# Matmuls on constants in the pauses of TensorE, in a two-layer decoder trunk on eight cores

## The chip, the cores and the metric

The kernel runs on the 8 cores of one Trainium2 chip, each core with its own engines: TensorE (PE, and PEld for its weight loads), VectorE (DVE), ScalarE (ACT), GpSimd (POOL) and SyncE (SP), which issues the transfers. The cores exchange nothing. The time of a run is that of its slowest core, in microseconds (us).

## The reference, cut to what matters

The input is x, 1024 tokens of 1024 channels, fp32. Two layers of the trunk are computed, each a token mixer and a squared-ReLU MLP with 4096 hidden channels, both ahead of a residual add and behind an RMSNorm; a last norm follows.

```python
h = x
h = h + fox_attention(rmsnorm(h, l0_norm_mix), l0_fox_w_qkv, l0_fox_w_f, l0_fox_b_f, l0_fox_w_o)
h = h + jnp.square(jax.nn.relu(rmsnorm(h, l0_norm_mlp) @ l0_mlp_w1)) @ l0_mlp_w2
h = h + pool_mixer(rmsnorm(h, l1_norm_mix), l1_pool_w, l1_pool_scale)
h = h + jnp.square(jax.nn.relu(rmsnorm(h, l1_norm_mlp) @ l1_mlp_w1)) @ l1_mlp_w2
return rmsnorm(h, final_norm)
```

`fox_attention` is causal softmax attention with 16 heads of 64 and a forget-gate bias that accumulates over the tokens. `pool_mixer` splits the channels into four groups of 256; for each it takes the trailing mean over 2, 4, 8 or 16 tokens minus the token, then a 256 by 256 matrix and a scale per channel.

## The kernel before, in words

A core owns 128 tokens and computes them to the end. It computes keys and values of all tokens that it may need itself, so each core reads the whole transposed x and all weights. Products need more than the 11 or so bits of TensorE's fast fp32r type, so each operand is split in a high and a low fp32r part, and a product is three matmuls: high by high, low by high, high by low. ACT makes the high parts, DVE the low ones. Weights come as units of 128 by 1024 fp32 (512 KB) in the order of the table `UNITS`; SP loads them into rings of buffers as TensorE releases these.

The program of each engine is an order written out by hand, with waits on semaphores. TensorE runs strictly in that order. The stages that the change touches are two:

1. **The first tiles** (lines 1288 to 1318). Values of the first four heads and the gate logits of all 1024 tokens are accumulated over 8 rows of x, a row being 128 channels (`k` 0 to 7). Eight banks of PSUM hold one tile of 128 tokens each. Row 0 comes in three pieces of columns (`X_PIECES`): tokens 512 to 767 (tiles 4 and 5), 768 to 1023 (tiles 6 and 7), then 0 to 511 (tiles 0 to 3). Each piece waits for the parts of x and of the weights `w_vg`. Behind row 0, TensorE waits for row 1 (`vg_lo_done`, then `xg_lo`), and then does 24 matmuls of 272 columns in each of the rows 1 to 7. In row 7, behind the second tile, stand 16 records of narrow matmuls that sum squares (line 1316).
2. **The pool stage** (lines 1404 to 1440 and 1522 to 1534). `pool_product(g)` multiplies by the 256 by 256 matrices (lines 1417 to 1419) into banks 0 to 3. `pool_windows(j)`, for j from 0 to 7, applies the window means as a matmul with a band matrix, four matmuls each (lines 1435 to 1438), into banks 4 to 7. The bands carry the norm's factor, so they are ready only when DVE and ACT have computed it. DVE then adds the result to the residual (line 1088), turns out `z_lo` of a later group (lines 1044, 1045) and `mlp_in_parts` (line 1080). Window j + 4 stands four steps ahead of the three groups of the second MLP's up product that use part j (`WINDOWS_AHEAD`, lines 1483 to 1485, 512 columns each).

GpSimd fills `ones` first of all (line 454) and then zeroes other buffers. `band`, of 128 by 512 fp32, is loaded early and is read by ACT and DVE in the pool stage.

Of the kernel before, what the change touches and what calls it, by code (L numbers as in the profile page):

```python
# [24 lines left out]
F32 = mybir.dt.float32  # L25
# [7 lines left out]
P = 128  # L33
# [13 lines left out]
HALF = 512  # L47
VQ = 256
VG = VQ + HEADS
# [3 lines left out]
FIRST_PIECES = len(X_PIECES) - KD + 1  # L53
# [29 lines left out]
POOL_EARLY = 1  # L83
POOL_BEFORE_STAT = 2
WINDOWS_AHEAD = 4

FIRST_LIMIT = 8
FIRST_AHEAD = 2
# [34 lines left out]
def build(nc, weights, w_vg, x_t, x_own, b_f, gains, pool_scale, key_cols, mask, tri_in, ident_in, band_in, band_halo_in,  # L123
          gain_out, out):
    ctx = ExitStack()
    with ctx:
        def sem(name):
            return ctx.enter_context(nc.semaphore(name))
# [4 lines left out]
        def at(name, shape, dt, off):  # L133
            return nc.alloc_sbuf_tensor_at(name, shape, dt, offset=base + off)
# [4 lines left out]
        ones = at("ones", [P, P], F32, 1024)  # L139
# [4 lines left out]
        band = at("window_band", [P, len(WINDOWS) * OWN], F32, 4512)  # L144
# [30 lines left out]
        vg_lo = at("w_vg_lo", [P, KD * VG], F32R, RA)  # L175
        vg_hi = at("w_vg_hi", [P, KD * VG], F32R, RA + 4 * KD * VG)
# [10 lines left out]
        SC = HT + 4608  # L187
# [6 lines left out]
        q_half = at("q_half", [P, QN], F32, SC + 8640)  # L194
        q_f32 = at("q_f32", [P, QN], F32, SC + 9216)
        diag = at("rstd_diagonals", [P, 2 * P], F32, SC)


        h_t = at("h_parts", [P, KD * Q2], F32R, HT)
# [41 lines left out]
        def bank(b, n=HALF):  # L241
            return ps[:, b * HALF:b * HALF + n]

        ident_s, mask_s, gains_s, bf_s, tri_s = (sem(n) for n in ("ident_in", "mask_in", "gains_in", "bf_in", "tri_in"))
        keys_s, pscale_s, band_s, band_halo_s, xr_s, gout_s = (sem(n) for n in (
            "keys_in", "pscale_in", "band_in", "band_halo_in", "residual_in", "gain_row_in"))
        x_in = [sem(f"x_in{i}") for i in range(len(X_PIECES))]
        vg_in = [sem(f"w_vg_in{i}") for i in range(KD)]
        vg_hi_done, vg_lo_done = sem("w_vg_hi"), sem("w_vg_lo")
        w_in_a = [sem(f"w_in_a{i}") for i in range(RING_A)]  # L250
        w_in_b = [sem(f"w_in_b{i}") for i in range(RING_B)]
        w_hi, w_lo, dn0_used, up1_used, dn1_used = (sem(n) for n in ("w_hi", "w_lo", "dn0_used", "up1_used", "dn1_used"))
        consts_ready, q_zeroed, e_zeroed = sem("consts_ready"), sem("q_zeroed"), sem("e_zeroed")
        xg_hi, xg_lo, sq_done, sq_added = sem("xg_hi"), sem("xg_lo"), sem("sq_done"), sem("sq_added")
        stat_full, ms_done, rt_done, newton, rstd_done = (sem(n) for n in ("stat_full", "ms_done", "rt_done", "newton",
                                                                            "rstd_done"))
# [195 lines left out]
        @block.gpsimd  # L452
        def _(gp):
            gp.memset(ones[:, :], 1.0).then_inc(consts_ready, 1)
            for i in range(2):
                gp.memset(q_hi[i][:, :].bitcast(F32), 0.0).then_inc(q_zeroed, 1)
                gp.memset(q_lo[i][:, :].bitcast(F32), 0.0).then_inc(q_zeroed, 1)
            gp.memset(gate_e[:, 0:HEADS], 0.0).then_inc(e_zeroed, 1)

            for p in range(PAIRS):  # L460

                gp.wait_ge(max_step, 3 * p + 3)
                gp.partition_all_reduce(max_all[:, :], max_tmp[p % 2][:, 0:Q2], P, bass.bass_isa.ReduceOp.max).then_inc(max_done, 1)


            n = KD * QN
            gp.wait_ge(x1_step, 2 * KD)
            gp.wait_ge(up_full, 4)
            gp.tensor_tensor(sq_r[:, :], xr[:, :], xr[:, :], ALU.mult).then_inc(sq1_step, 1)
            for step in range(3):  # L470
                n //= 2
                gp.wait_ge(sq1_step, step + 1)
                gp.tensor_tensor(sq_r[:, 0:n], sq_r[:, 0:n], sq_r[:, n:2 * n], ALU.add).then_inc(sq1_step, 1)

            gp.wait_ge(hid_lo, NF // 2)
            gp.wait_ge(inv1_step, 2)
            for g in range(len(WINDOWS)):
                gp.memset(z_stack[g][:, :].bitcast(F32), 0.0).then_inc(stacks_zeroed, 1)

            for j in range(1, KD - 1):  # L480
                if j == 1:
                    gp.wait_ge(sq2_done, 1)
                else:
                    gp.wait_ge(sq2_added, j - 1)
                gp.wait_ge(sq2_done, j + 1)
                gp.tensor_tensor(sq_r[:, 0:QN], sq_r[:, 0:QN], sq_r[:, j * QN:(j + 1) * QN], ALU.add).then_inc(sq2_added, 1)
            gp.wait_ge(dn0_full, KD)
            gp.memset(band_stack[:, :].bitcast(F32), 0.0).then_inc(stacks_zeroed, 1)
# [657 lines left out]
        def _(pe):  # L1146
            xg_hi_t = lambda k, c0, n: xg[:, k * T + c0:k * T + c0 + n]
            xg_lo_t = lambda k, c0, n: xg[:, (KD + k) * T + c0:(KD + k) * T + c0 + n]
# [136 lines left out]
                return mm if first else wide()  # L1285


            pe.wait_ge(consts_ready, 1)
            for n, (_, c0, c1) in enumerate(X_PIECES[:FIRST_PIECES]):

                tiles = range(c0 // P, c1 // P)
                pe.wait_ge(vg_hi_done, 1)
                pe.wait_ge(xg_hi, n + 1)
                for t in tiles:
                    pe.matmul(bank(t, VG), xg_hi_t(0, t * P, P), vg_hi[:, 0:VG], start=True, stop=False)
                pe.wait_ge(xg_lo, n + 1)
                for t in tiles:
                    pe.matmul(bank(t, VG), xg_lo_t(0, t * P, P), vg_hi[:, 0:VG], start=False, stop=False)
                pe.wait_ge(vg_lo_done, 1)
                for t in tiles:  # L1300
                    pe.matmul(bank(t, VG), xg_hi_t(0, t * P, P), vg_lo[:, 0:VG], start=False, stop=False)
            for k in range(1, KD):
                pe.wait_ge(vg_lo_done, k + 1)
                c = slice(k * VG, (k + 1) * VG)
# [117 lines left out]
            def pool_windows(j):  # L1422

                g = j // 2
                out_p = pooled_psum(j)
                halo_p = out_p[:, 0:HALO]
                own, halo = slice(g * OWN, (g + 1) * OWN), slice(g * HALO, (g + 1) * HALO)
                z, zh = slice(j * P, (j + 1) * P), slice(j % 2 * P, (j % 2 + 1) * P)
                pe.wait_ge(z_lo_done, 2 * g + 2)
                pe.wait_ge(z_twice_done, g + 1)  # L1430
                pe.wait_ge(band_hi_done, 3)
                pe.wait_ge(band_lo_done, 2 if g < 2 else 3)
                if j >= 4:
                    pe.wait_ge(x3_done, j - 3)
                pe.matmul(out_p, z_hi[:, z], band_hi[:, own], start=True, stop=False)
                pe.matmul(halo_p, z_stack[g][:, zh], band_stack[:, halo], start=False, stop=False)
                pe.matmul(out_p, z_hi[:, z], band_lo[:, own], start=False, stop=False)
                pe.matmul(out_p, z_lo[:, z], band_hi[:, own], start=False, stop=True).then_inc(pooled, 1)
# [84 lines left out]


            for j in range(KD + WINDOWS_AHEAD):
                if j < KD:
                    pool_windows(j)
                if j >= WINDOWS_AHEAD:
                    k = j - WINDOWS_AHEAD
                    pe.wait_ge(m_lo, k + 1)  # L1530
                    for c in range(FIRST_GROUPS):
                        if k == 0:
                            pe.wait_ge(z_lo_done, 2 * c + 2)
                        up_group(c, k)
# [101 lines left out]
```

## Time and profile before

| | |
|---|---|
| median of 3 runs | 537.3 us (536.12, 537.3, 598.43) |
| profiled execution | 537.99 us, span of its slowest core 536.2 us |
| other cores of that execution | 532.7 to 536.0 us |
| TensorE busy | 512.7 us, 96% of the span |
| VectorE, ScalarE busy | 397.2 us (74%), 358.9 us (67%) |
| chain that ended last | TensorE 76%, VectorE 15%, ScalarE 4%, transfers 2% |

The page names the share of time in which an engine had an instruction under way. A matmul's record is longer than the distance to the next one, since they are pipelined; the rate of TensorE is read from the distance of starts. The granted clock is a share of 2.4 GHz: 0.50 is the lower of its two levels, 1.2 GHz. The execution's own time is 1.8 us above the span of its slowest core.

### The profile page before, as it was taken

The page shows a single profiled execution, that of the slowest core. Times are in us where ns is not written, and L with a number is a line of the kernel's source. Part 1 is how long each engine was busy: PE and PEld are TensorE (multiplying, and loading weights), DVE is VectorE, ACT ScalarE, POOL GpSimd, SP SyncE. Part 2 cuts the span into 40 slices and gives each one's busy share as a digit, 9 for nine tenths or more (in the row PEclk, how much of TensorE's full clock was granted, in tenths as well). Part 3 has the DMA queues.
Part 4 walks back from the last instruction along what each step waited for, and adds up shares of the span by engine and source line. Part 5 has one row for each costly group of instructions (what it writes and reads, how often), then busy time and mean ns, then how long its engine had stood idle before and what let it go on. Part 6 is the DMA issues. An engine that isn't in the chain of part 4 may idle for free.

```text
span 536.2 us, 8481 instructions; the slowest of 8 cores (532.7 to 536.2 us)
## 1 busy us (share of the span) xinstructions
PE 512.7 (96%) x3400; PEld 475.0 (89%) x3400; DVE 397.2 (74%) x542; ACT 358.9 (67%) x609; POOL 23.5 (4%) x33
## 2 busy tenths in 40 slices
PE   4998979999999999999999999999999999999994
PEld 4997858999998999889999999999999878888883
DVE  2975385886178842887869799996777869798883
ACT  6936675952558436569446879893654669898761
POOL 1000101000000000000000050000000000000000
PEclk9999988999999999999999999999999989999998
DMA  8802411120221102213069999979878299999951
GB/s 204 286 23 97 157 45 40 39 79 1 80 78 40 41 0 79 79 40 118 2 184 314 344 356 294 289 219 314 261 266 275 81 304 286 325 339 339 313 198 39
DMA packets 27430, 92.11 MB, mean 172 GB/s; under 512 B 3584, under 2 KB 5120, under 8 KB 27392
## 3 DMA queue, kind: packets, MB, share of 16 engines
q1 hardware_dynamic: 27104, 91.42, 52.6%
q8 instruction: 27, 0.44, 0.4%
q10 hardware_dynamic: 288, 0.16, 0.1%
q14 instruction: 11, 0.09, 0.1%
HBM read 91.04 MB, written 0.52 MB: 171 GB/s over the span
## 4 chain that ended last, share of the span: by engine, by line
PE 76%; DVE 15%; ACT 4%; DMA 2%; issue 2%; SPq 0%; DVEq 0%; ACTq 0%
PE acc L1281 10%; DVE w_lob L789 8%; PE acc L1199 4%; PE acc L1200 4%; PE acc L1201 4%; PE acc L1181 4%; PE acc L1180 4%; PE acc L1179 4%; PE acc L1284 4%; PE acc L1483 3%; PE acc L1484 3%; PE acc L1485 3%; PE acc L1518 3%; PE acc L1516 3%; PE acc L1517 3%
## 5 line engine op out<-in xcount | busy, mean ns | idle before, releaser
L789 DVE TENSOR_TENSOR w_lob<-w_rawb,w_hib 128x1024 fp32r<-128x1024 f32 x138 | 164.1, 1231 | 11.7 <-ACT w_hib L506 11.2
L506 ACT ACTIVATE w_hib<-w_rawb 128x1024 fp32r<-128x1024 f32 x138 | 137.8, 1048 | 4.8 <-DMA w_rawb<-in_weights 4.7
L1281 PE MATMUL acc<-h_parts,w_hib 128*128 128x288 f32 x256 | 62.9, 336 | 0.8 <-DVE act_sb L1026 0.8
L1281 PE MATMUL acc<-hidden_parts,w_hib 128*128 128x288 f32 x256 | 63.0, 340 | 0.0
L1284 PE MATMUL acc<-hidden_parts,w_lob 128*128 128x144 f32 x256 | 58.0, 232 | 0.0
L598 ACT ACTIVATE logit<-acc,neg_decay_cols,key_scale 128x144 f32<-128x144 f32 x128 | 50.2, 485 | 10.4 <-PE acc L1256 4.6
L1284 PE MATMUL acc<-h_parts,w_lob 128*128 128x144 f32 x256 | 55.1, 235 | 0.6 <-DVE h_parts L1012 0.6
L1179 PE MATMUL acc<-w_hia,x_gain_parts 128*128 128x256 f32 x192 | 54.5, 284 | 0.0
L1181 PE MATMUL acc<-w_loa,x_gain_parts 128*128 128x256 f32 x192 | 54.3, 283 | 0.0
L1180 PE MATMUL acc<-w_hia,x_gain_parts 128*128 128x256 f32 x192 | 54.3, 283 | 0.0
L1199 PE MATMUL acc<-x_gain_parts,w_hia 128*128 128x512 f32 x128 | 50.9, 397 | 1.7 <-DVE w_loa L789 1.1
L1200 PE MATMUL acc<-x_gain_parts,w_hia 128*128 128x512 f32 x128 | 50.8, 397 | 0.0
L1201 PE MATMUL acc<-x_gain_parts,w_loa 128*128 128x512 f32 x128 | 50.5, 395 | 0.0
L1284 PEld LDWEIGHTS acc<-hidden_parts,w_lob 128*128 128x128 f32 x256 | 48.5, 191 | 0.2 <-DVE hidden_parts L1017 0.2
L1281 PEld LDWEIGHTS acc<-hidden_parts,w_hib 128*128 128x128 f32 x256 | 47.9, 189 | 0.0
L1284 PEld LDWEIGHTS acc<-h_parts,w_lob 128*128 128x128 f32 x256 | 47.0, 190 | 0.8 <-DVE h_parts L1012 0.8
L1281 PEld LDWEIGHTS acc<-h_parts,w_hib 128*128 128x128 f32 x256 | 46.1, 189 | 1.0 <-issue 1.0
L521 ACT ACTIVATE v_hi<-acc,rstd_col 128x256 fp32r<-128x256 f32 x32 | 14.3, 473 | 36.7 <-PE acc L1181 35.1
L1180 PEld LDWEIGHTS acc<-w_hia,x_gain_parts 128*128 128x128 f32 x192 | 36.8, 192 | 0.1
L1179 PEld LDWEIGHTS acc<-w_hia,x_gain_parts 128*128 128x128 f32 x192 | 36.8, 192 | 0.1
L1181 PEld LDWEIGHTS acc<-w_loa,x_gain_parts 128*128 128x128 f32 x192 | 36.8, 192 | 0.0
L929 DVE TENSOR_TENSOR max_tmp<-logit 128x1152 f32<-128x1152 f32 x8 | 10.9, 1358 | 33.5 <-ACT logit L598 33.5
(205 smaller groups left out, 1209.0 us busy)
## 6 DMA issues: line engine op xcount, KB each, us to landing
w_rawb<-in_weights SPq DMA_DIRECT2D x138, 512.0 KB, 8.1
w_rawa<-in_weights SPq DMA_DIRECT2D x22, 512.0 KB, 3.4
x_stage<-in_x_t SPq DMA_DIRECT2D x7, 512.0 KB, 10.9
w_vg_raw<-in_w_vg SPq DMA_DIRECT2D x7, 136.0 KB, 10.5
residual<-in_x_own SPq DMA_DIRECT2D x1, 576.0 KB, 4.6
gain_row<-in_gain_out SPq DMA_DIRECT2D x1, 512.0 KB, 9.1
out<-y_nat SPq DMA_DIRECT2D x2, 256.0 KB, 2.4
mask_f<-in_mask SPq DMA_DIRECT2D x1, 288.0 KB, 12.3
```

The costliest lines, as they stand in the source:

```text
L506: act.activation(hi[:, :], raw[:, :], ACT.Copy).then_inc(w_hi, 1)
L598: act.activation(lg[:, t * Q2 + half * QN:t * Q2 + (half + 1) * QN], ps[:, c0:c0 + QN], ACT.Identity, bias=ncol[:, t * HEADS + 2 * p + hal ...
L789: dve.tensor_tensor(lo[:, :], raw[:, :], hi[:, :].bitcast(F32), ALU.subtract).then_inc(w_lo, 1)
L1179: pe.matmul(dst, xg_hi_t(k, t * P, P), hi[:, c], start=(k == 0), stop=False)
L1180: pe.matmul(dst, xg_lo_t(k, t * P, P), hi[:, c], start=False, stop=False)
L1181: mm = pe.matmul(dst, xg_hi_t(k, t * P, P), lo[:, c], start=False, stop=(k == KD - 1))
L1199: pe.matmul(bank(proj_bank(n)), hi[:, w], xg_hi_t(k, c * HALF, HALF), start=(k == 0), stop=False)
L1200: pe.matmul(bank(proj_bank(n)), hi[:, w], xg_lo_t(k, c * HALF, HALF), start=False, stop=False)
L1201: mm = pe.matmul(bank(proj_bank(n)), lo[:, w], xg_hi_t(k, c * HALF, HALF), start=False, stop=(k == KD - 1))
L1281: wide = lambda: pe.matmul(dst[:, 0:Q2], hi[:, w], src[:, k * Q2:(k + 1) * Q2], start=first, stop=last)
L1284: mm = pe.matmul(dst[:, 0:QN], lo[:, w], src[:, k * Q2:k * Q2 + QN], start=False, stop=False)
L1483: pe.matmul(bank(c % 4), x_hi, hi[:, w], start=(k == 0), stop=False)
```

## The change

`idle(b, n, src)` issues n matmuls with `ones` as weights and 512 columns of `src`, plain fp32, into bank b with start and stop both set; nobody reads the result, and the next user of the bank overwrites it. They stand

- ahead of the first tile: four on a new buffer of ones, `idle_operand`, which GpSimd fills behind `ones` (a new wait of TensorE on `idle_ready`),
- behind piece 1 of row 0: one,
- in piece 2 of row 0, ahead of its last tile: four. The tiles 0 to 2 of the piece are now finished, and then tile 3, where all four tiles stood together,
- ahead of the first pool window: two on `band`; and behind `pool_windows(4)`, ahead of the first up product of the second MLP: two more.

```diff
+IDLE_FIRST, IDLE_PIECE, IDLE_ROW, IDLE_POOL = 4, 1, 4, 2
...
+        idle_in = at("idle_operand", [P, HALF], F32, SC + 1024)
...
             gp.memset(ones[:, :], 1.0).then_inc(consts_ready, 1)
+            gp.memset(idle_in[:, :], 1.0).then_inc(idle_ready, 1)
...
+            def idle(b, n, src):
+
+                for _ in range(n):
+                    pe.matmul(bank(b), ones[:, :], src[:, :], start=True, stop=True)
+
             pe.wait_ge(consts_ready, 1)
+            pe.wait_ge(idle_ready, 1)
+            idle(3, IDLE_FIRST, idle_in)
...
+                if n == 1:
+                    first_row(range(c0 // P, c1 // P))
+                    idle(3, IDLE_PIECE, idle_in)
+                elif n == FIRST_PIECES - 1:
+                    first_row(range(c0 // P, c1 // P - 1))
+                    idle(3, IDLE_ROW, idle_in)
+                    first_row([c1 // P - 1])
+                else:
+                    first_row(range(c0 // P, c1 // P))
...
             for j in range(KD + WINDOWS_AHEAD):
+                if j == 0:
+                    pe.wait_ge(band_s, 16)
+                    idle(7, IDLE_POOL, band)
                 if j < KD:
                     pool_windows(j)
+                if j == WINDOWS_AHEAD:
+                    idle(0, IDLE_POOL, band)
```

`first_row(tiles)` is the body of the loop of before: the three groups of matmuls with their waits, for the tiles given.

TensorE at the start of its program, row 0 of x, before:

```order
L1295 MATMUL acc<-w_vg_hi,x_gain_parts 128x272 x2
L1298 MATMUL acc<-w_vg_hi,x_gain_parts 128x272 x2
L1301 MATMUL acc<-w_vg_lo,x_gain_parts 128x272 x2
L1295 MATMUL acc<-w_vg_hi,x_gain_parts 128x272 x2
L1298 MATMUL acc<-w_vg_hi,x_gain_parts 128x272 x2
L1301 MATMUL acc<-w_vg_lo,x_gain_parts 128x272 x2
L1295 MATMUL acc<-w_vg_hi,x_gain_parts 128x272 x4
L1298 MATMUL acc<-w_vg_hi,x_gain_parts 128x272 x4
L1301 MATMUL acc<-w_vg_lo,x_gain_parts 128x272 x4
```

The same place in the changed kernel, from behind the four matmuls that now open the program:

```order
L1313 MATMUL acc<-w_vg_lo,x_gain_parts 128x272 x2
L1296 MATMUL acc<-idle_operand,ones 128x512
L1307 MATMUL acc<-w_vg_hi,x_gain_parts 128x272 x3
L1310 MATMUL acc<-w_vg_hi,x_gain_parts 128x272 x3
L1313 MATMUL acc<-w_vg_lo,x_gain_parts 128x272 x3
L1296 MATMUL acc<-idle_operand,ones 128x512 x4
L1307 MATMUL acc<-w_vg_hi,x_gain_parts 128x272
L1310 MATMUL acc<-w_vg_hi,x_gain_parts 128x272
L1313 MATMUL acc<-w_vg_lo,x_gain_parts 128x272
```

Nothing of the work has left row 0; its last tile now stands behind the four matmuls on constants, and row 1 behind that tile.

TensorE from the last pool window ahead of the second MLP to its first up product, before (the name in brackets is what the instruction waits for):

```order
L1436 MATMUL acc<-window_band_halo_parts,pool_z_halo_parts_141 128x16
L1437 MATMUL acc<-window_band_lo,pool_z_hi 128x128
L1438 MATMUL acc<-window_band_hi,pool_z_lo 128x128
L1483 MATMUL acc<-w_hib_190,mlp_in_parts 128x512 [waits w_lo,z_lo_done,m_lo]
```

and in the changed kernel:

```order
L1458 MATMUL acc<-window_band_halo_parts,pool_z_halo_parts_142 128x16
L1459 MATMUL acc<-window_band_lo,pool_z_hi 128x128
L1460 MATMUL acc<-window_band_hi,pool_z_lo 128x128
L1296 MATMUL acc<-window_band,ones 128x512 x2
L1505 MATMUL acc<-w_hib_191,mlp_in_parts 128x512 [waits w_lo,z_lo_done,m_lo]
```

The two matmuls on the band stand ahead of the wait for `m_lo`, and the two others ahead of the first window in the same way. On VectorE, ScalarE and SyncE no instruction is moved; GpSimd has the one memset more.

## Rows read from the trace of the kernel before

**Rows 1.** Cores: span and mean granted clock of three of the eight

```profile
core 0: 536.2 us, clock 0.983
core 4: 536.0 us, clock 0.987
...
core 6: 534.2 us, clock 0.986
```

**Rows 2.** Timeline, TensorE, core 0: start us, us, line, shape, count, [idle <- releaser]

```profile
5.52 0.79 PE L1295 MATMUL acc<-w_vg_hi,x_gain_parts 128*128 128x272 f32 x2 [5.52 <-ACT w_vg_hi L555]
...
9.73 0.66 PE L1301 MATMUL acc<-w_vg_lo,x_gain_parts 128*128 128x272 f32 x4
12.16 0.39 PE L1307 MATMUL acc<-w_vg_hi,x_gain_parts 128*128 128x272 f32 x1 [1.77 <-DVE w_vg_lo L845]
...
14.06 0.43 PE L1307 MATMUL acc<-w_vg_hi,x_gain_parts 128*128 128x272 f32 x1
14.29 0.43 PE L1308 MATMUL acc<-w_vg_hi,x_gain_parts 128*128 128x272 f32 x1
...
16.68 0.29 PE L1309 MATMUL acc<-w_vg_lo,x_gain_parts 128*128 128x272 f32 x1
16.81 0.29 PE L1307 MATMUL acc<-w_vg_hi,x_gain_parts 128*128 128x272 f32 x1
```

**Rows 3.** Windows, core 0: us; busy of PE, PEld, DVE, ACT, POOL; granted clock; DMA; GB/s

```profile
12.00:13.00 1.00, 0.84 (x5) 0.84 (x6) 0.11 (x1) 0.96 (x1) 0.00 (x0) 0.78 0.84 263
...
15.00:16.00 1.00, 1.00 (x6) 1.00 (x6) 1.00 (x1) 1.00 (x2) 0.00 (x0) 0.52 1.00 360
```

**Rows 4.** Timeline, VectorE, core 0, first tiles

```profile
14.43 0.43 DVE L845 TENSOR_TENSOR w_vg_lo<-w_vg_raw,w_vg_hi 128x272 fp32r<-128x272 f32 x1
```

**Rows 5.** Line 1307, min/median/max ns, first and last start us: cores 0, then 6

```profile
L1307 PE MATMUL acc<-w_vg_hi,x_gain_parts x56: 283/288/428, 12.2 to 36.3; 128*128 128x272 f32 x56
...
L1307 PE MATMUL acc<-w_vg_hi,x_gain_parts x56: 282/288/428, 11.7 to 35.0; 128*128 128x272 f32 x56
```

**Rows 6.** Timeline, TensorE, core 0: plain fp32 matmuls, two records each

```profile
42.91 0.59 PE L1323 MATMUL acc<-rstd_diagonals,ones 128*128 128x256 f32 x2
...
85.60 0.65 PE L1232 MATMUL acc<-sum_tmp,ones 128*128 128x288 f32 x2
```

**Rows 7.** Groups by line and shape: mean ns of one record

```profile
L1232 PE MATMUL acc<-sum_tmp,ones 128*128 128x288 f32 x16 | 5.2, 405 | 0.0
...
L1323 PE MATMUL acc<-rstd_diagonals,ones 128*128 128x256 f32 x2 | 0.6, 378 | 0.0
```

**Rows 8.** Timeline, GpSimd, core 0, the first memsets

```profile
0.73 0.20 POOL L454 MEMSET ones<- 128x128 f32 x1 [0.29 <-POOLq L1630]
0.87 0.34 POOL L456 MEMSET q_hi<- 128x288 f32 x1
```

**Rows 9.** Timeline, TensorE, core 0, pool stage

```profile
427.64 0.28 PE L1419 MATMUL acc<-w_lob,pool_in_parts 128*16 128x256 f32 x1
428.60 0.30 PE L1435 MATMUL acc<-window_band_hi,pool_z_hi 128*128 128x128 f32 x1 [0.67 <-ACT window_band_hi L722]
...
430.90 0.28 PE L1438 MATMUL acc<-window_band_hi,pool_z_lo 128*128 128x128 f32 x1
432.06 0.52 PE L1483 MATMUL acc<-w_hib,mlp_in_parts 128*128 128x512 f32 x1 [0.88 <-DVE mlp_in_parts L1080]
...
435.79 0.24 PE L1435 MATMUL acc<-window_band_hi,pool_z_hi 128*128 128x128 f32 x1
```

**Rows 10.** Windows, core 0 (two rows), then core 1 (two rows), pool stage

```profile
432.00:433.00 1.00, 0.94 (x3) 0.81 (x4) 1.00 (x5) 0.70 (x3) 0.00 (x0) 0.70 0.76 188
...
435.00:436.00 1.00, 1.00 (x6) 0.80 (x4) 0.00 (x0) 0.00 (x0) 0.00 (x0) 0.60 1.01 414
...
427.00:428.00 1.00, 0.14 (x2) 0.00 (x0) 0.94 (x4) 0.68 (x3) 0.00 (x0) 0.61 0.99 283
...
434.00:435.00 1.00, 1.00 (x5) 0.82 (x5) 0.76 (x1) 0.95 (x2) 0.00 (x0) 0.98 0.00 0
```

More of the change, by code:

```diff
@@ L253, in build @@
         consts_ready, q_zeroed, e_zeroed = sem("consts_ready"), sem("q_zeroed"), sem("e_zeroed")
+        idle_ready = sem("idle_ready")
         xg_hi, xg_lo, sq_done, sq_added = sem("xg_hi"), sem("xg_lo"), sem("sq_done"), sem("sq_added")
@@ L1285, in token_step, with first_row @@
                 return mm if first else wide()
+            def idle(b, n, src):
+                for _ in range(n):
+                    pe.matmul(bank(b), ones[:, :], src[:, :], start=True, stop=True)
             pe.wait_ge(consts_ready, 1)
+            pe.wait_ge(idle_ready, 1)
+            idle(3, IDLE_FIRST, idle_in)
             for n, (_, c0, c1) in enumerate(X_PIECES[:FIRST_PIECES]):
[L1291 to L1301, printed above, removed]
+                def first_row(tiles):
+                    pe.wait_ge(vg_hi_done, 1)
+                    pe.wait_ge(xg_hi, n + 1)
+                    for t in tiles:
+                        pe.matmul(bank(t, VG), xg_hi_t(0, t * P, P), vg_hi[:, 0:VG], start=True, stop=False)
+                    pe.wait_ge(xg_lo, n + 1)
+                    for t in tiles:
+                        pe.matmul(bank(t, VG), xg_lo_t(0, t * P, P), vg_hi[:, 0:VG], start=False, stop=False)
+                    pe.wait_ge(vg_lo_done, 1)
+                    for t in tiles:
+                        pe.matmul(bank(t, VG), xg_hi_t(0, t * P, P), vg_lo[:, 0:VG], start=False, stop=False)
+                if n == 1:
[7 more added lines that the diff above has]
+                    first_row(range(c0 // P, c1 // P))
             for k in range(1, KD):
```

## The prediction

> **What bounds the kernel now.** I read the page first: TensorE is busy in 96% of the span and holds 76% of the chain that ended last, so a microsecond that TensorE loses in a stretch where it never waits is a microsecond of the core. Then the list of cores [rows 1]: the run ends with core 0, core 4 is 0.2 us behind it, core 6 follows 2 us earlier. Then TensorE in order of time, and its granted clock in windows of 1 us, at the places where the change puts matmuls.
>
> *First tiles.* Row 0 of x is 24 matmuls from 5.52 us on; after it TensorE stands for 1.77 us until row 1 of x is there, at 12.16 [rows 2]. In window 12 to 13 the granted clock falls, and in 15 to 16 it is still 0.52 [rows 3]: shares of 0.78 and 0.52 put the fall at 12.56 and the rise at 15.96. While it is low, starts of 272-column matmuls are 0.227 us apart (14.06 and 14.29), afterwards 0.126 us (16.68 and 16.81) [rows 2]. The column reads 1.00 in the first microseconds, but the starts there are 0.227 us apart too until about 9.1, so TensorE begins the program at the lower level. Rows 1 to 7 of x then follow without a wait: row 2 begins at 16.81 [rows 2], though its inputs were done by 14.86 [rows 4]. Whatever shifts row 1's end shifts all that follows. The last start of line 1307 is 36.3 on core 0 and 35.0 on core 6, where the fall did not come [rows 5]; it came on two cores, 0 and 4, the two slowest.
>
> *Pool stage.* TensorE stands 0.67 us ahead of the first window and 0.88 us ahead of the first up product, at 432.06 [rows 9]. The clock is low from 432.40 to 435.80 on core 0, and from about 427.4 to 434.0 on core 1 [rows 10]. The pauses wait for ScalarE and VectorE (norm factor, band, `z_lo`, `mlp_in_parts`), not for TensorE's rate.
>
> **What an added matmul costs.** No row has a plain fp32 matmul of 512 columns. The nearest: two records of 288 columns take 0.65 us together, one 0.405, so the second starts 0.245 us after the first; with 256 columns 0.59 less 0.378, or 0.212 us [rows 6, 7]. That is 0.83 to 0.85 ns a column and record, at the higher level, against 0.44 for fp32r. An added matmul is two records of 512 columns: 2 x 512 x 0.84 ns = 0.86 us, and 1.71 us at the lower level. It is near both rows (same type, same weights), so I hold the price within 10%. The Trainium skill (FP8 and Floating Point Precision, TensorE Precision Notes) counts four passes for true fp32, and the rows agree (0.84 x 2 ns a column is four cycles at 2.4 GHz). Another page of it speaks for a lower price; that is the second rival.
>
> **The change part by part**, on core 0.
>
> 1. *Memset and first wait.* `ones` is done at 0.93, the new memset of 512 columns takes about 0.53 us (0.20 for 128 columns, 0.34 for 288) [rows 8], so TensorE starts near 1.5 us. The memsets behind it move by 0.5 us and are needed tens of microseconds later: nothing.
> 2. *Four matmuls first.* All at the lower level they would take 6.8 us and end at 8.3. The clock rises on the way: in the kernel before it rose 3.6 us after TensorE began on core 0. With a rise after 4.2 us, 2.5 of the four are done by then, the rest takes 1.3 us: end at 7.0. Bounds 6.3 (rise after 2.8 us) and 8.3 (no rise). Row 0 could have begun at 5.52, so it starts 1.5 us late (0.8 to 2.8).
> 3. *Row 0 with five more.* 24 x 0.126 = 3.0 us at the higher level, plus 5 x 0.86 = 4.3 us: it ends at 7.0 + 7.3 = 14.3 (13.6 to 15.6). Its third piece waits for nothing, since its inputs were in by 9.73 [rows 2] and the tiles now reach it about then. The pause of 1.77 us covers less than half of these 4.3 us and of the late start.
> 4. *Row 1* then runs from 14.3 at the higher level, 24 x 0.126 = 3.0 us, to 17.3. Before it ended at 16.81: **0.5 us lost on core 0** (-0.2 to +1.8), the clock's 1.7 us already given back. On a core that had no fall, row 1 began earlier, at 11.7 on core 6 [rows 5], and ran at the higher level, so there **2.0 to 2.6 us are lost**. Inputs of later rows are ready long before; nothing takes this back, and all stages behind follow TensorE.
> 5. *Two ahead of the windows.* The last product's record starts at 427.64, the array is free at 427.76; two at 0.86 end at 429.48, where the first window started at 428.60: 0.88 us late. The windows feed VectorE (line 1088, then `z_lo`, then line 1080), so `m_lo` comes 0.88 us late too, at 432.9.
> 6. *Two ahead of the first up product.* `pool_windows(4)` ends near 431.0 + 0.88 = 431.9; two end at 433.6. `m_lo` has been there since 432.9, so the first up product starts at 433.6 instead of 432.06: 1.54 us late.
> 7. *The clock in the pool stage* stays up, as TensorE now works through both pauses. The nine up products from 432.06 to 435.79 took 3.73 us; at the higher level, nine of 0.227 us, 2.04. So 1.69 us come back against 1.54: **0.15 us won on core 0**. On core 1 the low stretch is 6.6 us instead of 3.4, so up to 1.6 us more come back; I take 1.2, as some of it is windows with few columns.
>
> Sum on core 0: 536.2 + 0.5 - 0.15 = 536.6. Core 6: 534.2 + 2.5 - 0.15 = 536.6. Core 4: 536.0 + 0.4 - 1.3 = 535.1; the rest near 534. Slowest core 536.6, and 1.8 us more for the execution: 538.4, against 537.99 for the profiled one. That execution lies 0.7 us above the median of the runs shown, so I forecast **537.8 us**, with a range of its own of 536.3 to 539.4.
>
> The Trainium skill (TensorE: Matmul & The Clock Gate, Why this matters for your kernels) warns of idle gaps of TensorE that are longer than any of these pauses. By it the clock would not have fallen at all, and the change would give nothing back, 3.4 us more on core 0. The trace disagrees, so it gets no chance here: the clock fell behind a pause of 1.77 us, and in the pool stage behind one of 0.88.
>
> **The rivals.**
>
> - *The constants keep no clock up (slower).* The place is the second pause of the pool stage: if the clock still falls at 432.4 there, the two matmuls ahead of the first up product cost 3.4 us instead of 1.7, and the up products stay as slow as they were. One core in eight is enough, and the point from which it decides is a share of 0.50 ahead of 433.6. Against it: the windows' stretch is filled on both sides now. For it: between the fillings lie 2.3 us of windows of 16 and 128 columns, and core 1's clock fell already in the pause behind them [rows 10]. Fallen after the filling: 537.99 + 0.5 + 1.5 = 540.0; ahead of it 541.7.
> - *An added matmul costs half (faster).* Then the first four take 4 x 0.86 = 3.4 us at the lower level and end at 4.9, ahead of the first tile; row 0 with 5 x 0.43 takes 5.2 us and ends at 10.7, ahead of row 1's inputs at 12.1; the two in each pool pause take 0.86 us and fit it to 0.02 us. Nothing is delayed, core 0 gains 1.7 + 1.7, core 6 gains 1.7: slowest 532.8, time 534.6. For it: no row has 512 columns. Against it: both fp32 shapes in the trace. The Trainium skill (Perfetto Trace Analysis, Engine Utilization) halves the array's output rate for FP32_LOW_HIGH; if that held for the whole matmul, 512 columns would be 0.43 us, and this rival is what it would give. The rows here show the half rate for each of two records.
> - *The draw of the cores decides.* Where the clock falls varies from core to core in one execution (0 and 4 here in the first tiles, cores differ again in the pool stage). If none of the executions that count had a fall in the first tiles on its slowest core, the loss of 2.0 to 2.6 us stands in full against 0.15 to 1.4: 537.3 + 1.3 = 538.6; this lies in the forecast's own range.
> - *The filling is without effect on the end*, because the start is earlier than I think or the loss is taken back in the wait for the next weights behind row 7: 536.2 - 0.15, time 537 or just below; also in that range, nearly.
>
> **How the numbers follow.** Forecast with the third and fourth 0.67; half price 0.17; clock falls all the same 0.16. The range reaches from the half price (534.6, with 0.3 for its scatter: 534.3) to past the milder fall: 540.4. Left out are the harder fall and strays, some 0.15. 2% of 537.3 is 10.7 us, about what a measurement of this kernel can tell from no change; no case gets there. Faster by more 0.01, within 0.98, slower by more 0.01.
>
> **What the profile of the changed kernel would show.** Line 1296 with 26 records, about 600 ns each at the higher level if the price is right (0.43 us from start to start), 390 if it is half. First tile of row 0 at 7.0, not 5.5; row 1 at 14.3; line 1307's last start near 36.8 on all cores, where cores 0 and 6 were 1.3 us apart. No share under 1.00 from 9 to 20 us and from 425 to 437. First window 1.7 us behind the last product, first up product 4.1 us behind the first window. A first tile at 5.5 and row 1 at 12.2 would refute steps 2 and 3; a share of 0.50 ahead of the up products step 7.

## The result, and the profile after

| | before | change |
|---|---|---|
| median | 537.24 us (14 runs) | 539.42 us (14 runs) |
| ratio | | 1.0042, 95% interval 1.0033 to 1.0051 |
| profiled execution | 537.99 us, span 536.2 | 539.71 us, span 537.9 |
| row 1 of x starts: slowest core (0, then 3), mean of 8 cores | 12.2, 11.95 us | 15.4, 14.8 us |
| from there to the last pool product | 415.5, 412.7 us | 414.3, 412.4 us |
| from that product to the end of the core | 108.6, 109.3 us | 108.2, 108.2 us |

The change costs 2.2 us, or 0.4%: small, but the whole interval lies above 1. The forecast was 537.8: the time is in the range of 534.3 to 540.4 and at the very edge of the likeliest case's own (536.3 to 539.4). The sign held, the size did not: about 0.5 us more than before was forecast. (Highest times near 600 us in both kernels come from executions that the ratio leaves out.)

The list of cores, with their spans and mean granted clocks, answers to [rows 1]. Core 3 ends last, and core 1 first:

```profile
core 1: 533.3 us, clock 0.994
core 3: 537.9 us, clock 0.989
```

TensorE's line of the page says that it is busy in 97% of the span, where it was 96%. That is no progress; the 26 added records are part of it:

```profile
PE 521.6 (97%) x3426; PEld 476.6 (89%) x3426; DVE 396.5 (74%) x542; ACT 358.4 (67%) x609; POOL 24.0 (4%) x34
```

TensorE in order of time on core 3, first tiles (start, duration, line, shape, count), answers to [rows 2]. Row 0 of x, line 1295 before, is now line 1307; rows 1 to 7, line 1307 before, are line 1329:

```profile
1.55 6.70 PE L1296 MATMUL acc<-idle_operand,ones 128*128 128x512 f32 x8 [1.55 <-POOL idle_operand L459]
7.68 0.81 PE L1307 MATMUL acc<-w_vg_hi,x_gain_parts 128*128 128x272 f32 x2
...
11.56 3.60 PE L1296 MATMUL acc<-idle_operand,ones 128*128 128x512 f32 x8
14.60 0.69 PE L1307 MATMUL acc<-w_vg_hi,x_gain_parts 128*128 128x272 f32 x1
...
15.37 0.29 PE L1329 MATMUL acc<-w_vg_hi,x_gain_parts 128*128 128x272 f32 x1
```

Only the first row has an idle time. The first tile waits for the filling until 7.68 (before: 5.52), and tile 3 of row 0, whose inputs were there, waits for eight records that start at 11.56. Row 1 starts at 15.37, where it started at 12.16 on core 0 before. The records also tell where the filling ends. Two records of 272 columns behind each other start 0.13 us apart at the higher level, and 0.81 us for the two of the first tile is 0.4 us more than the 0.42 of every later pair: the first of them was issued while the array was still at the filling. So the filling ends near 8.1 us on this core, and near 6.7 on the earliest. It takes so different a time because the clock rises in its midst; the record in which it rises, on core 1 and then on core 7:

```profile
4.24 0.90 PE L1296 MATMUL acc<-idle_operand,ones 128*128 128x512 f32 x1
```

```profile
7.65 0.63 PE L1296 MATMUL acc<-idle_operand,ones 128*128 128x512 f32 x1
```

Line 1296 on the first tiles of core 3, and line 1329 on core 1 and then core 3 (minimum, median and maximum ns, first and last start):

```profile
L1296 PE MATMUL acc<-idle_operand,ones x18: 592/592/1191, 1.5 to 14.6; 128*128 128x512 f32 x18
```

```profile
L1329 PE MATMUL acc<-w_vg_hi,x_gain_parts x56: 283/288/371, 14.0 to 36.5; 128*128 128x272 f32 x56
```

```profile
L1329 PE MATMUL acc<-w_vg_hi,x_gain_parts x56: 283/288/370, 15.4 to 37.9; 128*128 128x272 f32 x56
```

592 ns for one record at the higher level is the price of the forecast, not that of the rival. The maximum of line 1329 is 371 ns where it was 428 [rows 5]: none of its 56 matmuls ran at the lower level. But over the eight cores its last start lies between 36.5 and 37.9, where it lay between 34.2 and 36.7; the mean is 2.3 us later.

The pool stage of core 3 answers to [rows 9]:

```profile
429.66 0.28 PE L1441 MATMUL acc<-w_lob,pool_in_parts 128*16 128x256 f32 x1
429.78 1.88 PE L1296 MATMUL acc<-window_band,ones 128*128 128x512 f32 x4
...
433.72 0.28 PE L1460 MATMUL acc<-window_band_hi,pool_z_lo 128*128 128x128 f32 x1
433.84 1.93 PE L1296 MATMUL acc<-window_band,ones 128*128 128x512 f32 x4
435.20 0.80 PE L1505 MATMUL acc<-w_hib,mlp_in_parts 128*128 128x512 f32 x1
```

The first window, not among these rows, starts 1.43 us behind the last product (before: 0.96), the first up product 4.1 us behind the first window (before: 3.46). The up product's record of 0.80 us, where 0.39 is usual, began while the array was still at the filling. The windows of core 3 (columns as in rows 3) show the clock up in both places:

```profile
12.00:13.00 1.00, 1.00 (x4) 0.52 (x3) 0.54 (x1) 1.00 (x3) 0.00 (x0) 1.00 1.00 334
435.00:436.00 1.00, 1.00 (x4) 0.54 (x3) 1.00 (x5) 0.88 (x4) 0.00 (x0) 1.00 0.91 361
```

All eight cores are the same in this: no share under 1.00 between 9 and 25 us or between 415 and 445 us. So the change kept the clock up in all the places that it fills. On the mean of the cores, row 1 is 2.9 us later, the stretch up to the last product 0.3 us shorter and the rest 1.1 us shorter, which leaves 1.5 us. The slowest core lost more (3.2) and won back 1.2 and 0.3.

The share has to be read with care at the start of the program, and one core of the kernel before shows why. Core 4, windows first, then its timeline:

```profile
14.00:15.00 1.00, 1.00 (x6) 1.00 (x6) 1.00 (x3) 1.00 (x2) 0.00 (x0) 1.00 1.00 305
```

```profile
14.13 0.43 PE L1308 MATMUL acc<-w_vg_hi,x_gain_parts 128*128 128x272 f32 x1
14.35 0.43 PE L1309 MATMUL acc<-w_vg_lo,x_gain_parts 128*128 128x272 f32 x1
...
16.66 0.29 PE L1308 MATMUL acc<-w_vg_hi,x_gain_parts 128*128 128x272 f32 x1
16.79 0.29 PE L1309 MATMUL acc<-w_vg_lo,x_gain_parts 128*128 128x272 f32 x1
```

The column reads 1.00, but the starts are 0.227 us apart, and they are so from the first matmul at 4.68 until 16.4 us: on this core the clock did not fall behind row 0, it had not risen yet. In the changed kernel it has risen on every core by 7.7 us. So the filling ahead of the first tile does two things, it raises the clock early and it delays the tile.

### The profile page after: what moved, and what is told of

Its sections match the earlier page's. It is cut to its first block, busy times and chain, and to the rows that moved or that the text cites. A ratio compares the mean times of both kernels' runs of the same rounds, so it can differ in the third digit from the quotient of the medians.

```text
span 537.9 us, 8536 instructions; the slowest of 8 cores (533.3 to 537.9 us)
## 1 busy us (share of the span) xinstructions
PE 521.6 (97%) x3426; PEld 476.6 (89%) x3426; DVE 396.5 (74%) x542; ACT 358.4 (67%) x609; POOL 24.0 (4%) x34
## 4 chain that ended last, share of the span: by engine, by line
PE 79%; DVE 14%; ACT 3%; issue 2%; DMA 1%; POOL 0%; DVEq 0%; ACTq 0%; POOLq 0%
PE acc L1286 10%; DVE w_lob L794 8%; PE acc L1204 4%; PE acc L1205 4%; PE acc L1206 4%; PE acc L1186 4%; PE acc L1185 4%; PE acc L1184 4%; PE acc L1289 4%; PE acc L1505 3%; PE acc L1540 3%; PE acc L1538 3%; PE acc L1506 3%; PE acc L1507 3%; PE acc L1539 3%; PE acc L1296 3%
## 5 line engine op out<-in xcount | busy, mean ns | idle before, releaser
L526 ACT ACTIVATE v_hi<-acc,rstd_col 128x256 fp32r<-128x256 f32 x32 | 14.3, 474 | 36.8 <-PE acc L1186 35.2
L1185 PEld LDWEIGHTS acc<-w_hia,x_gain_parts 128*128 128x128 f32 x192 | 36.8, 192 | 0.1
L1184 PEld LDWEIGHTS acc<-w_hia,x_gain_parts 128*128 128x128 f32 x192 | 36.8, 192 | 0.1
L1186 PEld LDWEIGHTS acc<-w_loa,x_gain_parts 128*128 128x128 f32 x192 | 36.8, 192 | 0.0
## 6 DMA issues: line engine op xcount, KB each, us to landing
mask_f<-in_mask SPq DMA_DIRECT2D x1, 288.0 KB, 12.7
```

The costliest lines, as they stand in the source:

```text
L1184: pe.matmul(dst, xg_hi_t(k, t * P, P), hi[:, c], start=(k == 0), stop=False)
L1185: pe.matmul(dst, xg_lo_t(k, t * P, P), hi[:, c], start=False, stop=False)
L1186: mm = pe.matmul(dst, xg_hi_t(k, t * P, P), lo[:, c], start=False, stop=(k == KD - 1))
```

## The experiments

All are written as differences to the changed kernel. Its counts are `IDLE_FIRST, IDLE_PIECE, IDLE_ROW, IDLE_POOL = 4, 1, 4, 2`. Each is compared with the kernel before on the same chip, and three chips occur; several share the same runs of the kernel before. The theory: the start's filling overruns its pauses and costs more than its clock gives back, the pool stage's filling gains a little.

### One half each

```diff
-IDLE_FIRST, IDLE_PIECE, IDLE_ROW, IDLE_POOL = 4, 1, 4, 2
+IDLE_FIRST, IDLE_PIECE, IDLE_ROW, IDLE_POOL = 4, 1, 4, 0
```

> The nine matmuls on constants at the start stay, the four of the pool stage are left out. Theory (the start loses, the pool stage wins): in the changed kernel row 1 of x begins at 14.0 to 15.4 us instead of 11.7 to 12.4, and from the last pool product to the end of a core it takes 108.1 to 108.2 us, against 108.2 to 109.8 before. So here the start's loss stands alone: row 1 at 14.0 to 15.4, pool stage as before, slowest core 0.3 to 1.5 us above the changed kernel's, 2.5 to 3.7 above the kernel before, ratio about 1.006 (1.0045 to 1.007). Rival (the delayed windows and up product of the pool stage are the loss): ratio at or under 1.002.

Measured: 539.34 us, ratio 1.0038 (1.0024 to 1.0052). Row 1 starts at 13.9 to 15.0 us. This is as slow as the whole change, and the ratio lies under the 1.0045 that was the least expected. So the start's filling makes the loss, but the pool stage's filling added to it gave nothing that can be measured. The pool stage alone:

```diff
-IDLE_FIRST, IDLE_PIECE, IDLE_ROW, IDLE_POOL = 4, 1, 4, 2
+IDLE_FIRST, IDLE_PIECE, IDLE_ROW, IDLE_POOL = 0, 0, 0, 2
```

> The four of the pool stage stay, the nine at the start are left out. Theory: first window 0.9 us and first up product 1.5 us later than before, relative to the last product, but no share of the granted clock below 1.00 there, so last product to end 108.1 us on every core: 0.3 to 1.5 us less than before; ratio 0.9975 to 0.9995. Rival (the delays are worth more than the clock): 1.001 to 1.003.

Measured: 536.06 us, 0.9978 (0.9964 to 0.9991). From the last product to the end every core takes 108.2 to 108.5 us, with no low share in the stage. Two each already overrun the pauses; the timeline of core 6:

```profile
425.68 1.88 PE L1296 MATMUL acc<-window_band,ones 128*128 128x512 f32 x4
...
429.74 1.93 PE L1296 MATMUL acc<-window_band,ones 128*128 128x512 f32 x4
431.10 0.80 PE L1505 MATMUL acc<-w_hib,mlp_in_parts 128*128 128x512 f32 x1
```

Why does a gain of 1.2 us vanish beside the other half? Two stretches of the kernel with only the start filled tell. The first window is the pause in the attention stage (65 to 100 us), the second the pool stage; core 4, the slowest, then core 0:

```profile
65.00:100.00 35.00, 31.53 (x157) 27.16 (x157) 25.07 (x31) 22.24 (x40) 4.08 (x2) 0.90 0.19 60
415.00:445.00 30.00, 28.34 (x184) 25.08 (x182) 21.99 (x48) 21.17 (x48) 0.65 (x2) 0.94 0.62 202
```

```profile
65.00:100.00 35.00, 31.52 (x164) 27.20 (x164) 26.40 (x33) 23.57 (x44) 4.08 (x2) 0.95 0.18 60
415.00:445.00 30.00, 28.77 (x173) 25.28 (x173) 21.89 (x47) 20.42 (x44) 0.15 (x1) 0.89 0.62 189
```

A share of 0.90 over 35 us is about 7 us at the lower level, 0.95 is half of that, and so with 0.89 and 0.94 over 30 us. In windows of 1 us the long stretches are 6.8 us and the short ones 3.4, in both places: on core 4 the first one begins in 77 to 78 (share 0.91) and ends in 84 to 85 (0.68). The core with the longer low stretch in the attention pause has the shorter one in the pool stage. In the four profiled executions with both places unfilled (this one, the kernel before, and the two of the other chip below), nine of 32 cores had 6.8 us in the attention pause, and all nine had 3.4 in the pool stage; of the other 23, 17 had 6.8. In three of the four such a core is the slowest one, and it has the least to win from the pool stage: 108.5 us from the last product to its end, against 108.2 in the whole change. This pattern is seen, not caused by an edit; whether it explains the whole difference between 0.9978 alone and nothing beside the start was not separated from the scatter of the slowest core.

### Half the columns

```diff
-                    pe.matmul(bank(b), ones[:, :], src[:, :], start=True, stop=True)
+                    pe.matmul(bank(b, 256), ones[:, :], src[:, 0:256], start=True, stop=True)
```

> All thirteen matmuls of the change, each on 256 columns instead of 512. Theory (price goes by columns, 0.43 us each at the higher level, 0.86 at the lower): the first four end at 5.0, row 0 ends at about 10.7, ahead of the inputs of row 1, so row 1 begins at 11.7 to 12.4 as before, without a fall of the clock behind it on any core; in the pool stage nothing is delayed and the clock stays up. Slowest core 2 to 3.5 us under before: ratio 0.9935 to 0.996. Rival (half the filling does not hold the clock): some cores show shares of 0.50 at 12 to 16 us or at 430 to 437, ratio 0.997 to 1.000.

Measured: 534.97 us, 0.9961 (0.9948 to 0.9974). The same count of matmuls at half the length turns 1.0042 into a gain; 0.996 was the least gain expected. From the last product to the end all cores take 106.7 to 107.3 us, 1.3 less on the mean than with full length, while the clock stays up. Row 1 starts at 11.5 to 13.4 us on seven cores. The eighth, core 6, ends last, and shows what filling doesn't guarantee (timeline, then windows of 1 us):

```profile
10.15 0.61 PE L1307 MATMUL acc<-w_vg_hi,x_gain_parts 128*128 128x272 f32 x3 [1.59 <-ACT x_gain_parts L556]
...
12.06 3.18 PE L1296 MATMUL acc<-idle_operand,ones 128*128 128x256 f32 x8
14.89 0.48 PE L1307 MATMUL acc<-w_vg_hi,x_gain_parts 128*128 128x272 f32 x1
...
15.45 0.28 PE L1329 MATMUL acc<-w_vg_hi,x_gain_parts 128*128 128x272 f32 x1
```

```profile
12.00:13.00 1.00, 1.00 (x5) 0.82 (x4) 0.97 (x1) 1.00 (x2) 0.00 (x0) 0.50 0.91 279
```

x came late there, TensorE stood 1.59 us ahead of the last piece of row 0 in spite of the matmul behind piece 1, and the clock fell. The four matmuls of row 0 then ran at the lower level ahead of a tile that was ready, at twice their price.

### Counts that fit the pauses

```diff
-IDLE_FIRST, IDLE_PIECE, IDLE_ROW, IDLE_POOL = 4, 1, 4, 2
+IDLE_FIRST, IDLE_PIECE, IDLE_ROW, IDLE_POOL = 2, 0, 2, 1
```

> 512 columns as in the change, but two matmuls first, none behind piece 1, two in row 0 and one in each pause of the pool stage: sizes that fit the pauses. Theory: as with half the columns, no start is late by more than 0.1 us; row 1 at 11.7 to 12.4, no fall, ratio 0.9935 to 0.996. Rival (position, not size, is what costs, above all the last tile of row 0 standing behind the filling): row 1 late by 0.5 us or more, ratio near 1.000.

Measured: 534.55 us, 0.9948 (0.9929 to 0.9966), and with the same kernel again 534.65, 0.9959 (0.9943 to 0.9976). Row 1 starts at 11.1 to 12.7 us (11.1 to 13.1 the second time), about as before the change, and the last product to the end takes 106.8 to 106.9 us. In the pool stage of core 4 the filling ends with the pause:

```profile
425.68 1.02 PE L1296 MATMUL acc<-window_band,ones 128*128 128x512 f32 x2
426.52 0.30 PE L1457 MATMUL acc<-window_band_hi,pool_z_hi 128*128 128x128 f32 x1
...
428.95 1.07 PE L1296 MATMUL acc<-window_band,ones 128*128 128x512 f32 x2
429.99 0.49 PE L1505 MATMUL acc<-w_hib,mlp_in_parts 128*128 128x512 f32 x1
```

First window 0.96 us behind the last product, first up product 3.5 behind the first window: both as in [rows 9], but at the higher clock throughout. One matmul of 0.86 us keeps the clock as well as two do. The rival is refuted too: the last tile of row 0 still stands behind two matmuls on constants, and row 1 is not late.

### The start taken apart

These ran on another chip, where the kernel before takes 543.87 us. There the granted clock is 0.85 to 0.91 from 430 to 490 us, in the second MLP, on every core of all four kernels traced on it (see the last section).

```diff
-IDLE_FIRST, IDLE_PIECE, IDLE_ROW, IDLE_POOL = 4, 1, 4, 2
+IDLE_FIRST, IDLE_PIECE, IDLE_ROW, IDLE_POOL = 4, 0, 0, 0
```

> Only the four matmuls ahead of the first tile, 512 columns each. Theory (row 0 has room for a late start, it is the five in row 0 that push row 1): the first tile starts at 6.3 to 7.7 us as in the changed kernel, row 0 at the higher level takes 3 us and ends at 9.8 to 10.7, ahead of the inputs of row 1 at 11.2 to 12.4, so row 1 is as early as before. The pause behind row 0 is then 1.5 to 2.5 us with a fall on some cores (3.5 us at the lower level, 1.7 us lost). Ratio 0.998 to 1.002. Rival (the late start of 1.5 us is carried to row 1): row 1 at 13 us or later, ratio 1.003 or more.

Measured: 543.52 us, 0.9994 (0.9974 to 1.0015). The first tile is as late as in the change (6.1 to 7.6 us), but row 1 starts at 11.2 to 12.5, so the late first tile costs nothing by itself: row 0 ends before row 1's inputs are there. The clock still falls behind row 0 on three of the eight cores, 1, 5 and 7; core 7:

```profile
12.00:13.00 1.00, 0.55 (x2) 0.56 (x3) 0.39 (x2) 1.00 (x2) 0.00 (x0) 0.50 0.90 297
```

The five behind and in row 0 without the four ahead of it:

```diff
-IDLE_FIRST, IDLE_PIECE, IDLE_ROW, IDLE_POOL = 4, 1, 4, 2
+IDLE_FIRST, IDLE_PIECE, IDLE_ROW, IDLE_POOL = 0, 1, 4, 0
```

> Only the five in row 0 (one behind piece 1, four ahead of the last tile). Theory: the first tile is at 4.7 to 6.2 us as before, the clock rises at 8 to 11 us, the one behind piece 1 costs 1.7 us at the lower level, the four 3.4 to 5 us: row 1 at 14.0 to 15.0, 2 to 3 us late on all cores without a fall behind it; ratio 1.003 to 1.0055. Rival (the first four are the loss): row 1 at 11.7 to 12.4, ratio at or under 1.000.

Measured: 547.26 us, 1.0059 (1.0040 to 1.0078), a little above what was expected, and row 1 at 14.7 to 16.4 us, also later than expected. Core 3:

```profile
9.26 1.91 PE L1296 MATMUL acc<-idle_operand,ones 128*128 128x512 f32 x2
...
12.18 3.60 PE L1296 MATMUL acc<-idle_operand,ones 128*128 128x512 f32 x8
...
15.98 0.29 PE L1329 MATMUL acc<-w_vg_hi,x_gain_parts 128*128 128x272 f32 x1
```

The whole loss of the start is in these five. The first of them takes 1.91 us here, as it runs at the lower level, where TensorE still is on this core without the four ahead (at the higher level such a matmul takes 1.02, as in the pool stage above); that is why row 1 is even later than in the change.

### The pause that the change leaves alone

The change leaves one long pause of TensorE alone: 3.04 us in the attention stage, on all eight cores of the kernel before. Behind it the clock was low for 3.4 us on six cores, 6.8 on core 0 and not at all on core 2. Three matmuls there and none elsewhere:

```diff
-IDLE_FIRST, IDLE_PIECE, IDLE_ROW, IDLE_POOL = 4, 1, 4, 2
+IDLE_FIRST, IDLE_PIECE, IDLE_ROW, IDLE_POOL = 0, 0, 0, 0
+IDLE_LULL = 3
...
+                    if p == 1 and t == 4:
+                        pe.wait_ge(band_s, 16)
+                        idle(6, IDLE_LULL, band)
```

> None of the change's thirteen; instead three matmuls of 512 columns on the band in the pause of 3.04 us in the scores of the second head pair (at 75 us), ahead of tile 4, into an unused bank. That pause is followed by 3.5 us at the lower level on most cores and 7.0 on some. Theory (a filling that ends inside the pause, 2.6 of 3.04 us, gives back half of the low stretch): no share under 1.00 from 65 to 100 us, scores not delayed, 1.7 us off most cores and up to 3.4 off those with 7.0; slowest core 1.5 to 3 us less, ratio 0.9945 to 0.997. Rival (ScalarE, not TensorE, bounds the stretch behind the pause, so its clock is worth nothing there): ratio 0.999 to 1.001 with the shares at 1.00 all the same.

Measured: 540.87 us, 0.9946 (0.9929 to 0.9963), the largest gain of one place, though on another chip than the others. Between 65 and 100 us no core has a low share. Core 1 with the edit, then the kernel before at this place on core 0:

```profile
72.65 2.73 PE L1300 MATMUL acc<-window_band,ones 128*128 128x512 f32 x6
75.75 0.40 PE L1260 MATMUL acc<-q_hi,k_hi 128*128 128x288 f32 x1 [0.37 <-ACT logit L604]
```

```profile
78.11 0.58 PE L1251 MATMUL acc<-q_hi,k_hi 128*128 128x288 f32 x1 [3.04 <-ACT logit L598]
```

The pause was 3.04 us; three matmuls fill it up to 0.37 us, and TensorE still waits for ScalarE behind them, so they delay nothing. The rival, that TensorE's clock is worth nothing there, is refuted. Where the clock had fallen a record of 288 columns took 0.58 us, now 0.40.

### Places together, and how much the start is worth

```diff
-IDLE_FIRST, IDLE_PIECE, IDLE_ROW, IDLE_POOL = 4, 1, 4, 2
+IDLE_FIRST, IDLE_PIECE, IDLE_ROW, IDLE_POOL = 2, 0, 2, 1
+IDLE_LULL = 3
... (the three lines with IDLE_LULL as above)
```

> The sizes that fit (two first, none, two in row 0, one in each pool pause) and the three in the pause at 75 us together. Theory: the gains add, 0.9948 less 0.003 to 0.0055: ratio 0.989 to 0.992, slowest core 529 to 531 us. Rival (no gain at 75 us): 0.9948 within 0.001.

Measured on the other chip: 539.85 us, 0.9926 (0.9905 to 0.9947), less than was expected and 1.0 us under the attention pause alone. Again on the first chip, each beside its partner:

> The kernel with the sizes that fit (two first, two in row 0, one in each pool pause) again, as the partner of the next two on their chip. The chip of the last four kernels lowered the clock in the second MLP as well (before 543.87 us), so its ratios can't be set beside those of the first four. Expected: 0.9948 within 0.0015.

> The same with three matmuls in the pause at 75 us, on the same chip as its partner. Theory (the gains add): 0.003 to 0.0055 under the partner, 0.989 to 0.992. Rival (a core that has its clock up there is the slowest anyway, so that the end gets less): 0 to 0.002 under the partner.

Measured: 534.65 us, 0.9959 (0.9943 to 0.9976), and 533.42 us, 0.9938 (0.9915 to 0.9961). The theory that the gains add misses: the attention pause is worth 0.0021 beside the fitted counts on this chip, at the upper edge of the rival's 0 to 0.002, and it was worth 0.0054 alone on the other. The slowest core of this execution, 6, had 3.4 us at the lower level from 33 us on, where nothing is filled, and so had core 4, the slowest, in the one on the other chip (from 34 us on); no other core of the two has such a stretch. With the pauses filled, the slowest core is one that lost its clock elsewhere. That fits the rival's reason, but no run fills that place.

```diff
-IDLE_FIRST, IDLE_PIECE, IDLE_ROW, IDLE_POOL = 4, 1, 4, 2
+IDLE_FIRST, IDLE_PIECE, IDLE_ROW, IDLE_POOL = 0, 0, 0, 1
+IDLE_LULL = 3
... (the three lines with IDLE_LULL as above)
```

> As the one before without the four at the start. Theory: falls in the first tiles come on about one core in four and cost 1.7 us, and one of eight cores has one nearly always, so the start's filling is worth 1 to 1.7 us of the slowest core: 0.002 to 0.003 above the one before. Rival (cores differ by when x arrives more than by the clock, so the slowest is another): within 0.001 of it.

Measured: 532.99 us, 0.9925 (0.9901 to 0.9949), the lowest time of all, 4.2 us under the kernel before and 6.4 under the change's. The four at the start were expected to be worth 0.002 to 0.003; without them the ratio is 0.0013 lower, with intervals that overlap, so no such worth shows. What an unfilled start still risks is in its profiled execution: core 6 waited 2.56 us ahead of row 1, had 6.8 us at the lower level, and ended last, at 532.2 against 527.6 to 531.1 for the others. The last one, pool stage alone with one each:

```diff
-IDLE_FIRST, IDLE_PIECE, IDLE_ROW, IDLE_POOL = 4, 1, 4, 2
+IDLE_FIRST, IDLE_PIECE, IDLE_ROW, IDLE_POOL = 0, 0, 0, 1
```

> Only one matmul of 512 columns in each pause of the pool stage, where the run with the four of the change had two. Theory (the second of each pair costs its full price, 0.9 and 0.65 us, and the clock is held by one): last product to end 106.8 us on every core instead of 108.3, first up product 4.4 us behind the last product as before, ratio 0.9945 to 0.9965 against 0.9978 with two. It also shows what the start's filling is worth beside it: the kernel with both measured 0.9948 and 0.9959; if this one is within 0.001 of their mean, nothing.

Measured on a third chip, where the kernel before takes 536.79 us: 534.85 us, 0.9966 (0.9953 to 0.9978), just past what was expected. With two each it was 0.9978 (0.9964 to 0.9991), so the ratios alone don't separate one from two. The traces do: with one each it is shorter by 1.4 us from the last product to the end, 106.7 to 107.1 us on all cores against 108.2 to 108.5. Beside the fitted start (0.9948 and 0.9959, on the first chip) the difference of 0.0007 to 0.0018 is not separable from the scatter: what a fitted filling of the start is worth stays open.

## Why the prediction was right and wrong

- **The readings.** Two were wrong. The clock did not fall on core 4 behind row 0, it was low there from the first matmul until 16.4 us, as shown above. And core 6 did lose its clock in rows 1 to 7: its longest record of line 1307 is 428 ns [rows 5], of the lower level, and its share is 0.56 from 34 to 35 us and 0.73 from 37 to 38, a low stretch from 34.1 to 37.5 over its last starts. The sum for core 0 stands on neither.
- **Step 1 and the price: right.** TensorE starts at 1.55 us, a record takes 592 ns, and four records in the pool stage 1.88 us from first start to last end, as 0.86 us for each matmul gives. The rival of half the price fell.
- **Step 2: the term that was mis-sized.** The four matmuls were to end at 7.0 us, with bounds of 6.3 and 8.3. The first tile's record starts at 6.3 to 7.7 us, but 0.4 us ahead of the array, so they end at 6.7 to 8.1: 1.1 us over on the slowest core. The records tell why it spreads. On core 1 the record at 4.24 us takes 0.90, on core 7 the one at 7.65 takes 0.63, both between the 1.06 of the lower level and the 0.59 of the higher, and all records ahead of them take 1.05 or more: so the clock rose near 4.9 us on core 1 and 7.7 on core 7, 3.3 and 6.2 us after TensorE began. I had taken 4.2. A value that differs from core to core was put into a sum for the slowest of eight at its middle.
- **Step 3: right, but for what it took over.** Row 1 starts at 14.0 to 15.4 us; 14.3 was forecast with bounds of 13.6 and 15.6. The slowest core stands at 15.4, 1.1 us over, all of it from step 2: from 8.1 on row 0 took the 7.3 us of the forecast. With 15.4 the sum would have been 537.7, where the profiled span is 537.9.
- **Step 4: right in mechanism.** All stages behind follow. That line 1307's last start would be near 36.8 on all cores missed: 36.5 to 37.9, a spread of 1.4, from the spread of step 2. The clock's return was counted at 1.7 us, and from row 1 to that last start it gave 1.6 (24.1 us on core 0 before, 22.5 on core 3 now). Up to the last product only 1.2 are left. The 0.4 to 0.5 us are lost behind the first tiles, between two different cores, and what they are stays open.
- **Steps 5 and 6: right in the sum.** The first up product was forecast 1.54 us late. It starts 5.54 us behind the last product instead of 4.42, 1.12 late, and its record is 0.4 us longer than usual as it waits for the array: 1.5 together. 4.1 us behind the first window was met; the first window itself was forecast 1.7 us behind the last product and starts 1.43 behind it, again with a record (0.62 us) longer than the usual 0.30.
- **Step 7: right.** The slowest core won 0.3 us from the last product to the end instead of 0.15, the mean core 1.1, and core 1, for which 0.15 and 1.2 more were forecast, 1.3. The clock stays up in all eight.
- The sum of the parts over the forecast on the slowest core, 1.1 + 0.5 - 0.2, is 1.4 us, against 1.3 found (537.9 less 536.6); in the medians it is 1.6, as the profiled execution of before lay 0.7 us above its median and that of the change 0.3.
- **What was luck.** The forecast of slower rested on 0.5 us lost against 0.15 won on core 0, with bounds of -0.2 to +1.8 on the loss alone. So the sign that came true was hardly more than a guess, and the time lies in the whole range because that reaches further than the forecast's own, for the rivals' sake.
- **The rivals.** In the changed kernel the clock fell in none of the filled places, and the price was not half. The draw of the cores (538.6) was nearer than the forecast, but not by its own mechanism as far as is traced: in the traced execution of before the slowest core did have the fall in the first tiles. Both lie under 539.4.
- The Trainium skill (TensorE: Matmul & The Clock Gate, Why this matters for your kernels) warns of longer gaps than those of 0.67 to 1.77 us here. The runs disagree for this kernel: one matmul in each pool pause removed 3.4 to 6.8 us at the lower level. In the attention stage, with its pause of 3.04 us, rule and runs agree on seven of the eight cores; core 2 kept its clock there.

## What to carry to other kernels

A matmul on constants keeps the clock only for the price of its own time, so it must end inside the pause: here one of 0.86 us in each of two pauses of 0.7 to 0.9 us gained 0.3%, and three in one of 3 us gained 0.5%. Two in each of the short pauses overran and kept 0.2%, and with the five in row 0 the kernel lost 0.4 to 0.6%. Ahead of work that is ready it costs nothing only as long as a later wait takes it up, as it did for four ahead of the first tile and for two in row 0; where the clock may still be low it costs twice. Where the time is that of the slowest of eight cores, a term that varies between cores goes into the sum at its far value, not its middle, and a gain counts only by what that slowest core has to win.

## What the runs showed of the hardware that was not expected

- Where the clock falls is not the same on all cores of one program: in the attention pause 0, 3.4 or 6.8 us at the lower level, in the pool stage 3.4 or 6.8, and long in the first went with short in the second on all nine cores seen.
- At the program's start TensorE stands at the lower level until 3.3 to 6.2 us after its first matmul when it works through (the changed kernel), and on core 4 of the kernel before, with pauses between the pieces, until 11.7 us after it. The column of the granted clock reads 1.00 there.
- The two chips differ on the same stage. Kernel before on the first chip, core 0, and the kernel with the attention pause filled on the second, core 1, both in the second MLP (columns as in rows 3):

```profile
440.00:450.00 10.00, 10.00 (x48) 8.34 (x47) 9.23 (x11) 9.04 (x12) 0.00 (x0) 1.00 0.95 304
```

```profile
440.00:450.00 10.00, 10.00 (x45) 8.43 (x44) 10.00 (x10) 8.78 (x11) 0.00 (x0) 0.85 1.01 301
```

TensorE works through in both. On the second chip a window of 1 us in there reads 0.81 (444 to 445) or 1.00 (458 to 459), and 0.85 is the mean of such stretches. The cores of the second chip take 113 to 116 us from the last product to their end, where 108.3 to 109.9 stood on the first; the kernel before takes 543.87 us instead of 537.2. On the third chip the share is 1.00 again. What lowers it, no run tells.
